# Pooling sums by scans on VectorE, one product and one sum for the new tokens' convolution, another spread of taps

**Trace summary.** The page is one execution under the profiler, slowest core; times in us unless marked ns, Lnnn a source line. Parts: engine busy times, 40 slices in busy tenths (PEclk is TensorE's granted clock), DMA queues, the critical chain, the costliest instruction groups (busy, mean ns, idle before and its releaser), DMA issues.

```text
span 1283.1 us, 18869 instructions; the slowest of 8 cores (1276.5 to 1283.1 us)
## 1 busy us (share of the span) xinstructions
PE 1185.2 (92%) x6396; PEld 612.6 (48%) x6396; DVE 646.6 (50%) x848; ACT 403.8 (31%) x687; POOL 186.3 (15%) x210
## 2 busy tenths in 40 slices
PE   2898999999989999998998989999985899999997
PEld 1343444444455666444564434444432456666443
DVE  3132221231299898766225899998555522222232
ACT  4386311224412211255544313211344421111111
POOL 0200001241161000001010470000023300000000
PEclk9898999999999999999999999999997999999998
DMA  8799743369624344237937826342255796444121
GB/s 234 122 202 200 146 77 60 134 134 198 115 50 83 67 70 79 83 109 139 193 55 188 206 50 115 69 83 65 99 131 148 178 192 128 66 76 74 66 98 65
DMA packets 41626, 149.11 MB, mean 116 GB/s; under 512 B 5120, under 2 KB 5760, under 8 KB 41504
## 3 DMA queue, kind: packets, MB, share of 16 engines
q0 software_dynamic: 22736, 81.96, 38.6%
q1 hardware_dynamic: 18512, 65.80, 15.7%
q10 hardware_dynamic: 288, 0.14, 0.0%
HBM read 203.40 MB, written 27.65 MB: 180 GB/s over the span
## 4 chain that ended last, share of the span: by engine, by line
PE 77%; DVE 7%; DMA 6%; issue 5%; ACT 4%; POOL 0%; DVEq 0%; SPq 0%; ACTq 0%; POOLq 0%
PE psg L457 25%; PE psu L462 25%; PE psd L495 21%; DMA sb_stg<-xp 4%; PE psd L542 3%; PE psd L517 2%; ACT sb_xn L688 2%; DVE sb_xb L915 1%; DMA xr<-sb_stg 1%; DVE sb_stg L888 1%; DVE sb_xa L915 1%; DVE sb_xb L918 1%; PE pst L554 1%; DMA sb_stg<-xr 1%; DVE sb_sg L953 1%
## 5 line engine op out<-in xcount | busy, mean ns | idle before, releaser
L495 PE MATMUL psd<-sb_w,sb_h 128*128 128x512 bf16 (+1 forms) x1496 | 328.1, 380 | 4.3 <-DVE sb_stg L888 4.3
L862 DVE TENSOR_TENSOR sb_h<-psu,sb_sg 128x368 bf16<-128x368 f32 (+1 forms) x220 | 131.7, 599 | 272.3 <-PE psu L462 258.3
L655 ACT ACTIVATE sb_sg<-psg 128x368 f32<-128x368 f32 (+1 forms) x220 | 115.6, 525 | 430.3 <-PE psg L457 413.9
L495 PEld LDWEIGHTS psd<-sb_w,sb_h 128*128 128x128 bf16 (+1 forms) x1496 | 148.0, 99 | 177.6 <-issue 7.8
L462 PE MATMUL psu<-sb_xb,sb_w 128*128 128x368 bf16 x1200 | 212.4, 320 | 7.1 <-DVE sb_h L862 7.1
L457 PE MATMUL psg<-sb_xb,sb_w 128*128 128x368 bf16 x1200 | 212.3, 320 | 5.0 <-ACT sb_sg L664 4.6
L457 PE MATMUL psg<-sb_xa,sb_w 128*128 128x512 bf16 x800 | 194.1, 386 | 17.1 <-ACT sb_xa L696 11.1
L462 PE MATMUL psu<-sb_xa,sb_w 128*128 128x512 bf16 x800 | 192.4, 384 | 4.2 <-DVE sb_h L862 4.2
L688 ACT ACTIVATE sb_xn<-sb_stg 128x1024 bf16<-128x1024 f32 (+1 forms) x68 | 71.7, 1054 | 312.0 <-DVE sb_stg L888 281.4
L462 PEld LDWEIGHTS psu<-sb_xb,sb_w 128*128 128x128 bf16 x1200 | 117.4, 98 | 78.9 <-issue 10.5
L457 PEld LDWEIGHTS psg<-sb_xb,sb_w 128*128 128x128 bf16 x1200 | 117.2, 98 | 75.4 <-issue 6.0
(11 more groups left out here) (90 smaller groups left out, 619.2 us busy)
## 6 DMA issues: line engine op xcount, KB each, us to landing
sb_w<-wgu POOLq DMA_DIRECT2D x88, 512.0 KB, 11.6
sb_w<-wd POOLq DMA_DIRECT2D x44, 512.0 KB, 5.1
xr<-sb_stg SPq DMA_DIRECT2D x32, 512.0 KB, 5.1
sb_stg<-xr SPq DMA_DIRECT2D x32, 512.0 KB, 4.3
sb_stg<-xp SPq DMA_DIRECT2D x30, 512.0 KB, 9.0
yp<-sb_stg SPq DMA_DIRECT2D x15, 512.0 KB, 2.6
sb_w<-win POOLq DMA_DIRECT2D x12, 512.0 KB, 14.4
sb_w<-wout POOLq DMA_DIRECT2D x8, 512.0 KB, 17.5
```

Of the source, the lines that this page charges most:

```text
L495: ins = e.matmul(psd[DNO[x] % 2][0:rows, :], lhsT=h[:, j, c0:c0 + rows], rhs=flat_w(n0, flat), start=(j == 0), stop=(j == JC - 1))
L655: e.activation(out=dst[:, 0:N], in_=psg[UNIT_NO[u] % 2][:, 0:N], func=AF.Silu).then_inc(a_g.s, 1)
L862: e.tensor_tensor(out=h[:, j, c0:c0 + N], in0=psu[UNIT_NO[u] % 2][:, 0:N], in1=sg_t[k][:, 0:N], op=ALU.mult).then_inc(v_un.s, 1)
```

**Old kernel.**

- median of 3 runs: 1283.68 us (1282.8 to 1287.3)
- profiled execution: 1284.65 us, span of its slowest core 1283.1 us
- busy: PE, DVE, ACT, POOL: 1185.2 us (92%), 646.6 us (50%), 403.8 us (31%), 186.3 us (15%)
- PE on the new tokens' taps (L521): 1.9 us, 32 products of 64 columns
- 380 to 500 us, gate and up of G 1 with the taps of G 0: PE busy 115.10 us, DVE 110.47, POOL 15.82
- 612 to 652 us, projection of G 1: PE busy 40.00 us, DVE 7.19, ACT 19.18
- 668 to 704 us, output projection of G 0: PE busy 30.83 us, DVE 18.66
- 704 to 770 us, gate and up of G 0 with the taps of G 1, first part: PE busy 60.31 us, DVE 60.70, POOL 38.00
- 770 to 867 us, the same, second part: PE busy 97.00 us, DVE 90.92, POOL 6.89

**Task.**

```python
def depthwise_causal_conv(u_ext, w, b):              # width 31, 512 channels
    out = lax.conv_general_dilated(u_ext, w[:, None, :], window_strides=(1,), padding="VALID", ...)
    return out + b

def multiscale_pool(p_ext, pos0, w_lin, scale):      # 4 channel groups, windows 2, 4, 8, 16
    cs = cumsum(p_ext)
    for g, w in enumerate(POOL_WINDOWS):
        means.append((cs[end] - cs[end - w]) / minimum(pos + 1, w))
    d = concatenate(means) - p_ext[:, 15:]
    return einsum("btgc,gcd->btgd", d, w_lin) * scale

# one layer
x = x + 0.5 * swiglu(rmsnorm(x, g1), w1g, w1u, w1d)
z = rmsnorm(x, gm) @ w_in + b_in
u = z[..., :512] * sigmoid(z[..., 512:1024]);  p_in = z[..., 1024:]
c = silu(layernorm(depthwise_causal_conv(concat(conv_prev, u), w_dw, b_dw)))
q = multiscale_pool(concat(pool_prev, p_in), pos0, w_pool, pool_scale)
x = x + concat(c, q) @ w_out + b_out
x = x + 0.5 * swiglu(rmsnorm(x, g2), w2g, w2u, w2d)
```

**Change tried.**

- The window sums move from POOL to DVE: one scan for each group of channels, `s[t] = s[t-1] + p[t] - p[t-w]`, over 1024 or 1040 columns, and for G 1 one more over the 304 columns of the new tokens and their history. They take the slots of units 2, 5, 8, 11, and `pooled` those of units 3, 6, 9, 12. A copy of the last sum is kept for the next group.
- The new tokens' taps leave PE (8 of 31) and the loop over taps (23 of 31): for each of the 4 chunks of channels one product over all windows and taps (128 x 1984) and one sum over taps, before the convolution of G 1, and a small add of the bias.
- Taps are spread anew: 3 before the first unit of the first stage, one beside each block of the first output projection, two for each unit of the second stage instead of one or two, 2 for each half of the down projection instead of 3.
- The last step of LayerNorm of G 0 on ScalarE (`ln_out`, with Silu) moves from the down projection into the projection of G 1, behind its units c = 2, t = 0 and t = 1.
- POOL keeps the weight loads and `add_bias`.

```diff
@@ scalar: projection of G 1 (ln_out(0, 0) and ln_out(0, 1) leave ln_first) @@
                 z(1, c, t)
                 if c < 2 and t == 0:
                     evacuate(("d1", 15 + c))
+                if c == 2 and t < 2:
+                    ln_out(0, t)
@@ tensor: conv @@
-                        if N > Np:
-                            for k in range(4 * CV[G]):
...
-                                ins = e.matmul(seqs(bank[:, Np:N]), lhsT=w, rhs=usext[:, c, :, k:k + DSEQ], start=(k == 0), stop=(k == 4 * CV[G] - 1),
-                                               skip_group_check=True)
@@ vector: conv, and new functions @@
                     ins = e.scalar_tensor_tensor(out=acc, in0=ubuf[:, c, k:k + Np], scalar=cc(C_WDW + k * 4 + c), in1=acc, op0=ALU.mult, op1=ALU.add)
-                    if G == 1:
-                        acc = seqs(c32[G][:, c, Np:NG[G]])
-                        ins = e.scalar_tensor_tensor(out=acc, in0=usext[:, c, :, k:k + DSEQ], scalar=cc(C_WDW + k * 4 + c), in1=acc, op0=ALU.mult, op1=ALU.add)
                     ins.then_inc(v_cv.s, 1)
+            def sample_conv(c):
...
+                windows = bass.AP(tensor=u.tensor, offset=u.offset, ap=[u.ap[0], u.ap[1], [1, DSEQ], [1, CONV_W]])
+                taps = consts[:, C_WDW:C_WDW + 4 * CONV_W].rearrange("p (k c) -> p c k", c=4)[:, c, :]
+                e.tensor_tensor(out=sprod, in0=windows, in1=taps.unsqueeze(1).unsqueeze(1).broadcast_to([128, NSS, DSEQ, CONV_W]), op=ALU.mult).then_inc(v_sc.s, 1)
+                e.wait_ge(v_sc.s, v_sc.at((c, 0)))
+                e.tensor_reduce(out=seqs(sacc[:, c, :]), in_=sprod, op=ALU.add, axis=mybir.AxisListType.X).then_inc(v_sc.s, 1)
+            def sample_bias(c):
+                e.wait_ge(v_sc.s, v_sc.at((c, 1)))
+                e.tensor_scalar(out=c32[1][:, c, NP[1]:NG[1]], in0=sacc[:, c, :], scalar1=cc(C_BDW + c), scalar2=None, op0=ALU.add)
+            def window_sums(G, g):
...
+                e.tensor_tensor_scan(out=sums_t[g % 2][:, 0:Np], data0=pext[:, g, PX:PX + Np], data1=pext[:, g, PX - w:PX - w + Np],
+                                     initial=stail[:, g:g + 1] if G else 0.0, op0=ALU.add, op1=ALU.subtract).then_inc(v_sum.s, 1)
+                if G == 1:
+                    e.tensor_tensor_scan(out=ssums_t[g % 2], data0=psx[:, g, PX:PX + NPS], data1=psx[:, g, PX - w:PX - w + NPS],
+                                         initial=0.0, op0=ALU.add, op1=ALU.subtract).then_inc(v_sum.s, 1)
@@ vector: beside_second @@
-                    conv(3 if n < 5 else len(pending["conv"]))
+                    conv(2 if n < 5 else len(pending["conv"]))
@@ vector: first stage @@
             pending["conv"] = [x for x in conv_order if x[0] == 0]
+            conv(3)
             for i, (j, t) in enumerate(gu_order(0, 1)[3:]):
                 hidden(0, 1, j, t)
-                if i in (3, 6, 10, 15):
-                    pooled(0, (3, 6, 10, 15).index(i))
+                if i in (2, 5, 8, 11):
+                    window_sums(0, i // 3)
+                elif i in (3, 6, 9, 12):
+                    pooled(0, i // 3 - 1)
                 else:
                     conv(1 + i % 2)
@@ vector: projection, output projection and second stage @@
+            for c in range(4):
+                sample_conv(c)
+            e.wait_ge(pe_u.s, pe_u.at(z_units(1)[-1]))
+            for c in range(4):
+                sample_bias(c)
             pending["conv"] = [x for x in conv_order if x[0] == 1]
             conv(4)
...
                 residual(v, 1, ("o", b, 1), 1.0)
+                conv(1)
                 normalise(v)
             for i, (j, t) in enumerate(gu_order(1, 0)):
                 hidden(1, 0, j, t)
-                if i in (2, 5, 9, 14):
-                    pooled(1, (2, 5, 9, 14).index(i))
+                if i in (2, 5, 8, 11):
+                    window_sums(1, i // 3)
+                elif i in (3, 6, 9, 12):
+                    pooled(1, i // 3 - 1)
                 else:
-                    conv(1 if i % 5 == 4 else 2)
+                    conv(2)
@@ gpsimd: history and sums are gone @@
-            cast_load(1 + 6 + CV[0])
-            history(0)
-            for g in range(3):
-                sums(0, g)
-            cast_load(3)
-            sums(0, 3)
...
+            cast_load(1 + 6 + CV[0] + JC - 1 + DSL + 6 + CV[1] + OSL + JC)
```

More of the change, by code:

```diff
@@ L26 @@
 PH = 15
+PX = 16
 WINS = (2, 4, 8, 16)
@@ L177 @@
 KIND = {"n1": 0, "d1": 1, "out": 2}
-POOLED = PH + HMAX
+POOLED = PX + HMAX
+NPS = NSS * (PH + DSEQ)
 def sg_users():
@@ L257, in build_program @@
         usext = sb("usext", (128, 4, NSS, CH + DSEQ), BF16)
-        psext = sb("psext", (128, 4, NSS, PH + DSEQ))
+        psx = sb("psx", (128, 4, PX + NPS))
         consts = sb("consts", (128, NCONST))
@@ L272, in build_program @@
         usnew = sb("usnew", (128, 4, ST))
-        ptail = sb("ptail", (128, 4, PH))
+        ptail = sb("ptail", (128, 4, PX))
+        stail = sb("stail", (128, 4))
         psnew = sb("psnew", (128, 4, ST))
@@ L284, in build_program @@
         h32 = hbuf[:, :].bitcast(F32)
-        o = JC * HMAX // 2 - 6 * POOLED - 2 * NSS * (PH + DSEQ)
+        o = 8 * HMAX // 2
         pext = h32[:, o:o + 4 * POOLED].rearrange("p (g n) -> p g n", n=POOLED)
         o += 4 * POOLED
[L288 to L291, removed]
+        sums_t = [h32[:, o + i * HMAX:o + (i + 1) * HMAX] for i in range(2)]
+        sprod = h32[:, o:o + NSS * DSEQ * CONV_W].rearrange("p (s i k) -> p s i k", i=DSEQ, k=CONV_W)
+        o += 2 * HMAX
+        ssums_t = [h32[:, o + i * NPS:o + (i + 1) * NPS] for i in range(2)]
+        o += 2 * NPS
+        sacc = h32[:, o:o + 4 * ST].rearrange("p (c n) -> p c n", n=ST)
+        assert o + 4 * ST <= JC * HMAX // 2
+        psext = psx[:, :, PX:].rearrange("p g (s n) -> p g s n", n=PH + DSEQ)
         cnv = [xT[G][:, 0:KC:2, :] for G in range(2)]
@@ L370, in build_program @@
         a_c = sig("a_c", ln_steps)
-        v_const = sig("v_const", range(4))
+        v_const = sig("v_const", range(5))
         v_hb = sig("v_hb", range(1))
@@ L384, in build_program @@
         v_hist = sig("v_hist", range(4))
+        v_hp = sig("v_hp", range(2))
+        v_sum = sig("v_sum", [(G, g, k) for G in range(2) for g in range(4) for k in (("p", "s") if G else ("p",))])
+        v_sc = sig("v_sc", [(c, i) for c in range(4) for i in range(2)])
         v_ut = sig("v_ut", range(4))
@@ L390, in build_program @@
         g_b = sig("g_b", [("d1", b) for b in BLOCKS[0]] + [("out", b) for b in BLOCKS[1]])
-        g_hist = sig("g_hist", range(2))
-        g_sum = sig("g_sum", [(G, g, k, i) for G in range(2) for g in range(4) for k in (("p", "s") if G else ("p",)) for i in range(g + 1)])
         def weight_landed(n):
@@ L507, in conv @@
                     e.wait_ge(v_hist.s, v_hist.at(3))
-                    e.wait_ge(d_cast.s, d_cast.total())
                 for c in range(4):
@@ L517, in conv @@
                             ins = e.matmul(bank[:, 0:Np], lhsT=w, rhs=ubuf[:, c, c0 + k:c0 + k + Np], start=(k == 0), stop=(k == 4 * CV[G] - 1))
-                        if N > Np:
-                            for k in range(4 * CV[G]):
-                                w = ring[(n0 + k // 4) % NW][:, (k % 4 * 4 + c) * 128:(k % 4 * 4 + c + 1) * 128]
-                                ins = e.matmul(seqs(bank[:, Np:N]), lhsT=w, rhs=usext[:, c, :, k:k + DSEQ], start=(k == 0), stop=(k == 4 * CV[G] - 1),
-                                               skip_group_check=True)
                         ins.then_inc(pe_d.s, 1)
@@ L671, in z @@
                     e.wait_ge(ready.s, ready.at(u))
-                    ins = e.activation(out=pext[:, g, PH + c0:PH + c0 + Np], in_=bank[pair][:, 0:Np], func=AF.Identity, bias=cc(C_BIN + 8 + g))
+                    ins = e.activation(out=pext[:, g, PX + c0:PX + c0 + Np], in_=bank[pair][:, 0:Np], func=AF.Identity, bias=cc(C_BIN + 8 + g))
                     if N > Np:
@@ L707, in conv @@
                         x = ("c", G, c, t)
+                        Np = min(N, NP[G] - c0)
                         e.wait_ge(pe_d.s, pe_d.at(x))
-                        e.activation(out=c32[G][:, c, c0:c0 + N], in_=psd[DNO[x] % 2][:, 0:N], func=AF.Identity, bias=cc(C_BDW + c)).then_inc(a_cv.s, 1)
+                        e.activation(out=c32[G][:, c, c0:c0 + Np], in_=psd[DNO[x] % 2][:, 0:Np], func=AF.Identity, bias=cc(C_BDW + c)).then_inc(a_cv.s, 1)
             def ln_copies(G, t):
@@ L737, in ln_out @@
                 e.wait_ge(v_ln.s, v_ln.at((G, t, 4)))
+                if t:
+                    e.wait_ge(a_c.s, a_c.at((G, t - 1, 3)))
                 for c in range(4):
@@ L752, in ln_first @@
                     ln_std(0, 1)
[L753 to L756, removed]
             def ln_second(i):
@@ L924, in history @@
                     e.tensor_copy(out=ubuf[:, c, 0:CH], in_=ubuf[:, c, NP[0]:NP[0] + CH]).then_inc(v_hist.s, 1)
+            def sample_conv(c):
+                if c:
```

(44 more changed lines are left out.)

**Predicted.** It took TensorE, busy 1185.2 of 1283.1 us, as the bound, so only its waits near taps and pooling could be won. Terms of -15 and about +3 us gave net -12 us: 1271 us, 8 times in 10 between 1262 and 1283.

**After the run.** Run time went down by 0.81%.

The changed kernel took 1273.66 us (median of 20 runs) against 1283.91 us: the ratio is 0.9919, with a 95% interval of 0.9908 to 0.9930, so it is faster by 10.3 us. The two profiled executions, 1284.65 and 1272.24 us, lie 12.4 us apart. In two of the 20 executions the cores of one die had a granted clock of 0.81 to 0.84 and the kernel took 1461 and 1483 us; such executions are left out of all ratios here.

What follows compares the result with a forecast made beforehand.

Steps and rivals of the forecast that it cites:

- -15 us and +3 us: TensorE's path: 9 us of `hidden` waits, 4 us at the second projection, 1.9 us of products go; about 3 us return.
- the mechanism that it put first: Stages with sums beside taps: GpSimd's sums slow VectorE (1.86 against 1.32 us a tap), and VectorE holds TensorE up.
- 9 us forecast: TensorE's waits for VectorE's `hidden` beside the taps: 9 of the 11.3 us were to go.
- 1.9 us forecast for TensorE's products: New tokens' convolution taps: 1.9 us of products were to leave TensorE's path.
- VectorE's 35.7 us: New tokens' small taps on VectorE (L918): the change was to remove 35.7 us of work.
- -4 and +3 us forecast: Second projection: 4 of 4.6 us go as `ln_out` moves; about 3 us return from Silu between Tanh and three earlier taps.
- 17.5 us forecast: New tokens' products and sums on VectorE: about 17.5 us added where it was nearly idle, ending about as output projection starts.
- 1.3 to 2.4 us forecast: Eight scans on VectorE: 1.3 to 2.4 us each, bounded by a tap and a double-length operation.
- the way that the prediction saw to 1295 us: Scans and products take twice the figures, VectorE is 15 us late for the output projection, units delayed in both stages: about 1295 us.
- The wait of the output projections: TensorE's 27.2 us wait in the output projections, mostly in the second one, was to stay.

**Why the prediction was right.**

The prediction was 1271 us, from -15 us and +3 us; the time was 1273.66 us, 10.3 us less than before. Range and direction held, and the mechanism that it put first was the main one. That the number came so close is luck: gains that were forecast too low or not at all (5.4 us and 5.6 us) and losses that were not seen (10.9 us) cancelled. Below, the tap stages are the two gate and up stages beside which VectorE does the taps; stage times are medians of the cores.

- **Main cause: GpSimd's window sums slowed VectorE's taps, and VectorE held TensorE up.** This was predicted, and it is shown: the kernel before with nothing but the sums left out spends 162.3 and 156.1 us in the two tap stages instead of 170.4 and 162.7 us; the changed kernel 162.3 and 156.4 us. Two taps took 5.59 us beside sums and 2.47 us alone.
- **Its size was too low: 9 us forecast, 14.4 us measured** (8.1 + 6.3). The term took 9 of the 11.3 us that the list of TensorE's waits gave to `hidden`. All 11.3 us went, and the list holds only a part of the loss: each of its nine waits is counted 0.16 us too short (1.4 us), because the profile ends the products ahead of a wait that much late, and behind the longest wait, 3.1 us, 16 products took 5.51 instead of 3.78 us, at a granted clock of 0.70 (1.7 us).
- **Taps spread anew: not in the sum, worth most of 5.6 us.** The down projection behind the second tap stage fell from 97.8 to 92.3 us. Three taps beside each half made VectorE late, and TensorE waited 4.3 us. With the old spread put back alone in the changed kernel this stage took 96.0 us.
- **New tokens' taps: 1.9 us forecast for TensorE's products, 0.6 us found there, and nothing from VectorE's 35.7 us.** With these taps put back alone, the convolution products rise by 0.6 us, the output projection by 1.3 us, the down projection falls by 1.1 us, and the second tap stage stays at 156.4 us. The kernel took 1273.61 and 1276.04 us with them and 1273.66 us without, no difference that these few runs can show.
- **`ln_out` and three more taps before LayerNorm: -4 and +3 us forecast, -1.7 us measured** over the down projection and the second projection (141.2 to 139.5 us). The wait at the projection fell from 4.6 to 0.3 us. The Silu that moved between the Tanh steps cost TensorE nothing that shows: the projection itself, from ScalarE's first instruction of it to TensorE's first convolution product, took 42.5 us after 43.2 us. LayerNorm's statistics got new waits, the longest 2.5 us; which part of them belongs to the three taps was not tried.
- **Losses that the prediction did not see: 8.1 us in the first stage and 2.8 us at the end.** It priced the compute of the change and not its two transfers. The load of the pooling state went from 128 to 512 pieces, and a block of x that the first stage waits for stood behind it in the queue: ScalarE waited 17.41 us for the block instead of 9.60 us. With both transfers laid out as one piece for each partition, and nothing else changed but a memset that the longer load replaces, the kernel took 1262.42 us, 0.9811 of the time before.
- **Products and sums of the new tokens: 17.5 us forecast, 24.1 us measured** (15.2 + 8.9). They were 6.6 us longer than forecast from the nearest row, and no loss shows: the four taps behind them ended as the first residual of the output projection began (668.3 us), and that projection took 38.8 us after 39.7 us. The large scans took 2.28 and 2.38 us, within the 1.3 to 2.4 us forecast; four short ones of 0.77 us were not in the sum. So the way that the prediction saw to 1295 us, scans and products at twice its figures and VectorE late for the output projection, did not come.
- **The wait of the output projections stayed,** as forecast: 27.2 us before, 30.0 us after.

**What to carry to other kernels.**

Where two engines slow each other, price the shift of work by the stage in which they overlap, from the time of one instruction beside the other engine and alone; here 48.6 us of sums on an engine that was 15% busy cost 14.4 us. The waits that the list credits to that engine fell short of the price: 11.3 us here. A new layout in on-chip memory changes the shape of the transfers that fill it: count their pieces, and look at what stands behind them in the same queue. Busy time that an engine loses off the critical path (here 35.7 us of small taps) is worth nothing, while the same engine's burst of three taps beside each half of a down projection was worth some 4 us.

**What the runs showed of the hardware.**

VectorE's groups by shape in the kernel after, 335 to 960 us (busy us, mean ns; idle before):

```profile
L935 DVE TENSOR_TENSOR sb_h<-sb_usext,sb_consts 128x1984 f32<-128x1984 bf16 x4 | 15.2, 3794 | 0.3
L937 DVE TENSOR_REDUCE sb_h<-sb_h 128x64 f32<-128x1984 f32 x4 | 8.9, 2220 | 0.4
L961 DVE TENSOR_TENSOR_SCAN sb_h<-sb_h 128x1024 f32<-128x1024 f32 x4 | 9.1, 2284 | 0.1
L973 DVE SCALAR_TENSOR_TENSOR sb_q<-sb_h 128x1024 bf16<-128x1024 f32 x4 | 4.9, 1215 | 0.0
```

- The scan takes 2.28 us for 1024 columns, the two-input difference of the same width 1.22 us. The page "DVE: opcode table, instruction layouts, handler registers and perf-mode slots" of the Trainium skill states in "6. Datapath and trigger behaviour" that this scan runs at half throughput; the rows agree (2.28 against 1.22 us).
- The product over overlapping windows, with taps that lie four columns apart, takes 3.79 us for 1984 columns, while a product of 2048 columns in rows took 2.28 us. Which of the two operands slows it was not tried.
- What a sum costs VectorE is not in proportion to VectorE's work. From 751 us in the kernel before, beside sums that ran from 748.65 to 759 us, a small tap of 64 columns took 1.95 us; in the down projection it took 0.28 us:

```profile
751.61 1.95 DVE L918 SCALAR_TENSOR_TENSOR sb_xb<-sb_usext,sb_consts,sb_xb 128x64 f32<-128x64 bf16 x1
869.18 0.28 DVE L918 SCALAR_TENSOR_TENSOR sb_xb<-sb_usext,sb_consts,sb_xb 128x64 f32<-128x64 bf16 x1
```

- A wait of TensorE cost more than itself. In the kernel before, behind waits of 1.0 and 3.3 us in the down projection, 44 products took 11.34 us, and the next 44 of the same line took 9.51 us. The granted clock was 0.89 from 896 to 912 us and 1.00 on both sides, so part of that stretch ran at the lower of the two levels (1.2 and 2.4 GHz). Pieces of the chain of work:

```profile
900.21 11.34 PE psd L495 x44
912.80 9.51 PE psd L495 x44
```
